# Turning the gathered rows of an expert loop on VectorE in place of TensorE

**Trace summary.** How to read it: one execution, slowest core, us unless ns; L and a number is a source line. 1 busy time by engine, 2 the same in 40 slices (tenths; PEclk the granted TensorE clock), 3 DMA queues, 4 the chain that set the end, 5 groups by cost and what they waited for, 6 DMA issues and landing times. The chain is left out here.

```text
span 2022.2 us, 26516 instructions
## 1 busy us (share of the span) xinstructions
PE 1949.2 (96%) x8550; PEld 974.8 (48%) x8550; DVE 748.4 (37%) x1957; ACT 407.9 (20%) x905; POOL 393.0 (19%) x385
## 2 busy tenths in 40 slices
PE   8998999999999999998999999999999999999997
PEld 4453544444444444444447666554444444444443
DVE  4863442222222222245443775352222222222227
ACT  3113111111111111111002775021111111111111
POOL 0003001111111111100111998200111111111110
PEclk9999999999999999998999999999999999999999
DMA  7266957999999999977500000965999999999977
GB/s 245 60 135 244 364 206 310 398 414 400 414 398 383 398 398 404 403 312 318 116 35 1 1 2 23 418 240 218 389 401 407 411 412 390 401 408 417 380 317 326
DMA packets 118833, 602.57 MB, mean 298 GB/s; under 512 B 38668, under 2 KB 42764, under 8 KB 80496
## 3 DMA queue, kind: packets, MB, share of 16 engines
q1 hardware_dynamic: 91120, 535.72, 67.3%
q0 software_dynamic: 27648, 65.99, 8.3%
HBM read 544.08 MB, written 92.27 MB: 315 GB/s over the span
## 5 line engine op out<-in xcount | busy, mean ns | idle before, releaser
L482 PE MATMUL moe_bank<-moe_weights,moe_xgT 128*128 128x512 f32 x1024 | 462.1, 605 | 16.8 <-DMA moe_weights<-in_ex_weights 16.4
L482 PEld LDWEIGHTS moe_bank<-moe_weights,moe_xgT 128*128 128x128 f32 x1024 | 191.7, 192 | 236.9 <-issue 219.2
L849 DVE TENSOR_TENSOR moe_hid<-moe_sil,moe_bank 128x256 f32<-128x256 f32 x98 | 41.3, 421 | 664.7 <-ACT moe_sil L704 664.7
L352 POOL DMA_INDIRECT y<-moe_xy,moe_rows x94 | 95.0, 1011 | 922.5 <-DVE moe_idx L829 539.4
L515 PE MATMUL moe_bank<-moe_weights,moe_hidT 128*128 128x512 f32 x512 | 230.5, 593 | 0.0
L485 PE MATMUL moe_bank<-moe_weights,moe_xgT 128*64 128x512 f32 x512 | 226.6, 595 | 0.0
L485 PE MATMUL moe_bank<-wide,moe_xgT 128*64 128x512 f32 x512 | 226.6, 595 | 0.0
L704 ACT ACTIVATE moe_sil<-moe_bank 128x256 f32<-128x256 f32 x98 | 37.7, 384 | 663.7 <-PE moe_bank L482 462.4
L857 DVE TENSOR_SCALAR moe_xy<-moe_bank,moe_sgate 128x512 f32<-128x512 f32 x98 | 73.6, 751 | 208.0 <-PE moe_bank L515 138.5
L337 POOL DMA_INDIRECT moe_xy<-h,moe_idx x98 | 100.2, 1022 | 251.6 <-issue 197.3
L515 PEld LDWEIGHTS moe_bank<-moe_weights,moe_hidT 128*128 128x128 f32 x512 | 92.5, 191 | 93.4 <-issue 93.4
(11 more groups left out here) (406 smaller groups left out, 2474.3 us busy)
## 6 DMA issues: line engine op xcount, KB each, us to landing
moe_weights<-in_ex_weights SPq DMA_DIRECT2D x96, 2048.0 KB, 19.6
moe_weights<-in_ex_weights SPq DMA_DIRECT2D x96, 1024.0 KB, 18.2
wide<-in_ex_weights SPq DMA_DIRECT2D x34, 2048.0 KB, 23.3
wide<-in_ex_weights SPq DMA_DIRECT2D x34, 1024.0 KB, 15.2
y<-moe_xy SPq DMA_DIRECT2D x8, 4096.0 KB, 28.2
moe_weights<-y SPq DMA_DIRECT2D x16, 1024.0 KB, 19.3
wide<-y SPq DMA_DIRECT2D x8, 1024.0 KB, 14.2
odd_win<-in_od_w_in_heads SPq DMA_DIRECT2D x1, 4288.0 KB, 20.4
```

What stands on the lines that cost most here:

```text
L352: pool.indirect_dma_start(out=y_dram[:, :], out_offset=IndirectOffsetOnAxis(ap=rows[k][:, 0:1], axis=0), in_=y[k], in_offset=None, bounds_ ...
L482: mm = pe.matmul(bG[:, :], xgT[:, n, :], wgu[j][:, :, n, :], start=(n == 0), stop=(n == KC - 1))
```

**Starting point.**

| | before |
|---|---|
| median of 3 runs | 2026.97 us (2024.21 to 2030.71) |
| span of the profiled execution | 2022.2 us |
| PE busy | 1949.2 us (96%) |
| VectorE (DVE) busy | 748.4 us (37%) |
| ScalarE (ACT) busy | 407.9 us (20%) |
| GpSimd (POOL) busy | 393.0 us (19%) |
| mean DMA rate | 298 GB/s |
| mean granted TensorE clock | 0.988 |

**Reference program.**

```python
def expert_rows(args):
    tok, g, e = args
    xb = x_pad[tok]                      # rows of the tokens of one expert
    h = jax.nn.silu(xb @ w_gate[e]) * (xb @ w_up[e])
    return (h @ w_down[e]) * g[:, None]
...
routed = jnp.zeros((n + 1, d), x.dtype).at[row_tok].add(y_rows.reshape(n_rows, d))[:n]
shared = (jax.nn.silu(xt @ s_gate) * (xt @ s_up)) @ s_down
return (routed + shared).reshape(bsz, seq, d)
```

**Modification.** The rows transposes of TensorE, their PSUM tiles and the two copies go. VectorE turns each gathered tile itself, with 16 transposes of [32 partitions x 256 elements], in blocks of 32x32, straight into SBUF. The block turn permutes the order in which the 1024 elements of a row meet the partitions, and the host stores the gate and up weights in that order. `xgT` becomes three tiles, one for each step of a round; two lie in the space of `g.xT`, which is free after the shared expert's gate-up. Lists, one-hot tiles and gathers are made four steps ahead in place of three, with one more of each ahead of the loop.

```diff
-NBP = NBT + 2
+NBP = NBT + 3
+QP = P // 4
...
-        xgT = s.sb("xgT", [P, KC, P])
+        own_xgT = s.sb("xgT", [P, KC, P])
...
+        xgT = [flat_xT[:, k * KC * P:(k + 1) * KC * P].rearrange("p (k t) -> p k t", k=KC) for k in range(STEPS - 1)] + [own_xgT[:, :, :]]
...
             def gather_next(t, k):
                 b = step_no(t, k)
-                pool.wait_ge(idx_ready, b + STEPS + 1)
-                pool.wait_ge(xT_done, b + 1)
-                gather(b + STEPS, k)
+                pool.wait_ge(idx_ready, b + STEPS + 2)
+                pool.wait_ge(xgT_ready, b + 2)
+                gather(b + STEPS + 1, (k + 1) % STEPS)
...
+            gather_next(-1, STEPS - 2)
             gather_next(-1, STEPS - 1)
             send(-1, STEPS - 1)
...
-            def rows_transposes(t, k):
-                b = step_no(t, k)
-                pe.wait_ge(gathered[k], 16 * uses(t, k) + 16)
-                if begun(b):
-                    pe.wait_ge(xT_a, b)
-                    pe.wait_ge(xT_v, b)
-                for n in range(KC):
-                    mm = pe.transpose(bX[n // 4][:, (n % 4) * P:(n % 4 + 1) * P],
-                                      xg[k].rearrange("t (k c) -> t c k", c=KC)[:, n, :], c["ident"])
-                mm.then_inc(xT_done, 1)
...
             def gate_up(t, k):
...
-                pe.wait_ge(xT_a, b + 1)
-                pe.wait_ge(xT_v, b + 1)
+                pe.wait_ge(xgT_ready, b + 1)
...
             gate_up(-1, 2)
-            rows_transposes(0, 0)
             pe.wait_ge(sh_hidT_ready, NT)
             hidden_transposes(-1, 2)
             slot_list(0, 2)
             gate_up(0, 0)
-            rows_transposes(0, 1)
+            slot_list(1, 0)
             pe.wait_ge(acc_ready, NT)
             down(-1, 2)
             for t, last in rounds(pe):
                 for k in range(STEPS):
                     hidden_transposes(t, k)
                     if not last:
-                        slot_list(t + 1, k)
+                        slot_list(*later(t, k, STEPS + 1))
                     if not last or k + 1 < STEPS:
                         gate_up(*later(t, k, 1))
-                    if not last or k + 2 < STEPS:
-                        rows_transposes(*later(t, k, 2))
                     down(t, k)
...
+            def turn_rows(t, k, first=0, end=16):
+
+                b = step_no(t, k)
+                if first == 0:
+                    dve.wait_ge(gathered[k], 16 * uses(t, k) + 16)
+                    if begun(uses(t, k)):
+                        dve.wait_ge(gu_done, b - STEPS + 1)
+                    elif k < STEPS - 1:
+                        dve.wait_ge(sh_gu_done, NT)
+                for n in range(first, end):
+                    a, q = n // 4, n % 4
+                    last = dve.transpose(xgT[k][QP * q:QP * q + QP, :, QP * a:QP * a + QP],
+                                         xg[k][QP * a:QP * a + QP, KC * QP * q:KC * QP * (q + 1)].rearrange("t (c j) -> t c j", j=QP))
+                if end == 16:
+                    last.then_inc(xgT_ready, 1)
...
             shared_hidden(3)
-            copy_rows(-1, 2)
+            turn_rows(-1, 2)
             shared_sum(2)
             shared_sum(3)
             hidden(-1, 2)
-            copy_rows(0, 0)
+            turn_rows(0, 0)
             keep(0, 0)
             take_list(0, 2)
             hidden(0, 0)
-            copy_rows(0, 1)
+            turn_rows(0, 1)
             one_hot(1, 0)
+            take_list(1, 0)
+            one_hot(1, 1)
             scale(-1, 2)
             for t, last in rounds(dve):
                 for k in range(STEPS):
                     if not last or k + 1 < STEPS:
                         keep(*later(t, k, 1))
                     if not last:
-                        take_list(t + 1, k)
+                        take_list(*later(t, k, STEPS + 1))
+                    if not last or k + 2 < STEPS:
+                        turn_rows(*later(t, k, 2))
                     if not last or k + 1 < STEPS:
                         hidden(*later(t, k, 1))
-                    if not last or k + 2 < STEPS:
-                        copy_rows(*later(t, k, 2))
                     if not last:
-                        one_hot(*later(t + 1, k, 1))
+                        one_hot(*later(t, k, STEPS + 2))
...
-    parts = [w[k].reshape(layers, experts, P, -1) for k in ("ex_w_gate", "ex_w_up", "ex_w_down")]
+    rows = lambda m: m.reshape(layers, experts, 4, KC, QP, DE).transpose(0, 1, 2, 4, 3, 5).reshape(layers, experts, P, KC * DE)
+    parts = [rows(w["ex_w_gate"]), rows(w["ex_w_up"]), w["ex_w_down"].reshape(layers, experts, P, HC * D)]
```

More of the change, by code:

```diff
@@ L131, in moe_layer @@
                   xy[:, 0:2, :], xy[:, 2:4, :], two_rows(weights, 6), two_rows(weights, 7)]
-        place = xgT
+        place = own_xgT
         tok = s.sb("tok", [P, 2])
@@ L138, in moe_layer @@
         posT, selT, gateT = [early[0:E, 6 * NT * E + q * SEQ:6 * NT * E + (q + 1) * SEQ] for q in range(3)]
-        flat_xgT = xgT[:].rearrange("p k t -> p (k t)")
+        flat_xgT = own_xgT[:].rearrange("p k t -> p (k t)")
         rw = flat_xgT[:, 0:KC * E].rearrange("p (c e) -> p c e", c=KC)
@@ L176, in moe_layer @@
         hot_ready, list_done, idx_ready, listed_ready = s.sem("hot_ready"), s.sem("list_done"), s.sem("idx_ready"), s.sem("listed_ready")
-        kept, xT_done, cleared = s.sem("kept"), s.sem("xT_done"), s.sem("cleared")
+        kept, xgT_ready, cleared = s.sem("kept"), s.sem("xgT_ready"), s.sem("cleared")
         gathered = [s.sem(f"gathered{k}") for k in range(STEPS)]
         scattered = [s.sem(f"scattered{k}") for k in range(STEPS)]
-        xT_a, xT_v = s.sem("xT_copied_act"), s.sem("xT_copied_dve")
         gu_done, silu_ready, hid_ready = s.sem("gu_done"), s.sem("silu_ready"), s.sem("hid_ready")
@@ L279, in _ @@
                 if last:
-                    sp.wait_ge(xT_done, b + STEPS)
+                    sp.wait_ge(gu_done, b + STEPS - 1)
+                    sp.sem_inc(loading, 1)
+                    sp.wait_ge(xgT_ready, b + STEPS)
+                    sp.sem_inc(loading, 1)
+                    sp.wait_ge(gathered[0], 16 * uses(t, 0) + 32)
                     sp.sem_inc(loading, 1)
@@ L481, in gate_up @@
                     if not paired(t, k):
-                        mm = pe.matmul(bG[:, :], xgT[:, n, :], wgu[j][:, :, n, :], start=(n == 0), stop=(n == KC - 1))
+                        mm = pe.matmul(bG[:, :], xgT[k][:, n, :], wgu[j][:, :, n, :], start=(n == 0), stop=(n == KC - 1))
                     else:
                         for h in range(2):
-                            mm = pe.matmul(bG[HP * h:HP * h + HP, :], xgT[:, n, HP * h:HP * h + HP], wgu[2 + h][:, :, n, :],
+                            mm = pe.matmul(bG[HP * h:HP * h + HP, :], xgT[k][:, n, HP * h:HP * h + HP], wgu[2 + h][:, :, n, :],
                                            start=(n == 0), stop=(n == KC - 1))
@@ L618, in _ @@
             shared_gate_up(3, 0, 8)
-            rows_transposes(-1, 2)
             shared_down(2)
@@ L693, in shared_copy_hidden @@
                 act.activation(hidT[:].rearrange("p c t -> p (c t)"), bH[:, 0:DE], ACT.Copy).then_inc(sh_hidT_ready, 1)
-            def copy_rows(t, k):
-                act.wait_ge(xT_done, step_no(t, k) + 1)
-                act.activation(xgT[:, 0:4, :].rearrange("p k t -> p (k t)"), bX[0][:, :], ACT.Copy).then_inc(xT_a, 1)
             def silu(t, k):
@@ L838, in keep @@
                 dve.tensor_copy(sgate[k][:], listed[k][:, 2:3]).then_inc(kept, 1)
-            def copy_rows(t, k):
-                dve.wait_ge(xT_done, step_no(t, k) + 1)
-                dve.tensor_copy(xgT[:, 4:8, :].rearrange("p k t -> p (k t)"), bX[1][:, :]).then_inc(xT_v, 1)
+            def turn_rows(t, k, first=0, end=16):
[12 more added lines that the diff above has]
+                    last.then_inc(xgT_ready, 1)
             def hidden(t, k):
@@ L1138 @@
 NCH = SEQ // LC
-QP, NQ = P // 4, (TAPS + 1) // 4
+NQ = (TAPS + 1) // 4
 HQ = SEQ + 4 * (NQ - 1)
```

**Predicted.** TensorE, 98% busy in the expert loop, was taken as first limit, DMA 2% behind. Loop -30 us, ahead of it +26 and last steps -6 gave -10 us, 2017 us; predicted 2016 us, range 1985 to 2045.

**Effect.** Change in run time: +1.9%.

| | before | after |
|---|---|---|
| median | 2028.84 us (2024.21 to 2031.33, 4 runs) | 2065.36 us (2063.18 to 2069.51, 4 runs) |
| span of the profiled execution | 2022.2 us | 2063.3 us |
| PE busy | 1949.2 us (96%) | 1906.5 us (92%) |
| VectorE (DVE) busy | 748.4 us (37%) | 1372.8 us (67%) |
| ScalarE (ACT) busy | 407.9 us (20%) | 349.6 us (17%) |

The changed kernel is slower: the ratio is 1.0192, with a 95% interval of 1.017 to 1.0214 (the two medians alone give 1.018). TensorE has 43 us less to do, and the time is 36.5 us longer.

A forecast was written before the change was run, and what follows sets the result against it.

The forecast's parts named there:

- VectorE can carry the turning in the loop: Expert loop: sixteen turns cost VectorE at most 6.7 us a step beside 2.2 us of other work, and fit beside gate-up matmuls.
- What the loop gives back: Expert loop: transposes leaving TensorE save 30 us in all, from 22 up to about 45, limited by what DMA hands out.
- What the part ahead of the loop costs: Ahead of each layer's loop: late turns cost some 16 us a layer less 3 us of transposes, 26 us in all.
- the three waits: Ahead of the loop: a late first turn (3 us), gate-up (0,0) behind 6 us of turning, step (1,0)'s list matmuls behind the next.
- Most of the delay shows in the end: Ahead of the loop: DMA has slack but waits for slots to come free, so most of the 26 us shows.
- -30 + 26 - 6: Whole kernel: -30 us in the loop, +26 ahead of it, -6 in the last steps (about 3 a layer); sum -10 us.
- The way to end slower that the prediction priced: Loop: a turn takes 0.65 us, not 0.42; VectorE needs over 12.5 us a step, about 2085 us; any slower result 0.3.

**Why the prediction was wrong.**

The main cause of the 36.5 us is not in the loop. It is the three turns that VectorE makes ahead of it, in each layer. There every turn of 7.2 us stands in a row with work that TensorE waits for. With those three tiles put back on TensorE, and all turns of the loop left on VectorE, the kernel took 2022.5 us against 2030.2 of the kernel before; with the three tiles alone on VectorE it took 2071.9. So by the medians that part costs 42 to 43 us, where the prediction had 26, and the rest of the change gives back 6.5 to 8, where it had 36.

- **VectorE can carry the turning in the loop: right, the size nearly so.** At most 6.7 us a step were forecast for 16 turns; it was 7.2 (436 ns each, one starting 448 ns after the other). They end before the hidden product is needed. With half the gate-up loads left out, TensorE was busy in all of 450 us and a step took 10.74 us.
- **What the loop gives back: wrong.** This is the first step that failed. The prediction took the DMA engines' busy share of 98% for a reserve of 2%, saw room for a higher rate, and put 30 us on it. The rate was 402 GB/s before, 404 after and 402 with the first tiles on TensorE, whatever TensorE asked for; there was no reserve. The transposes were worth 0.85 us a step where DMA didn't bound (40.6 us over the 48 steps of layer one, with half the gate-up loads left out), and not the 1.1 us of their busy time, as what follows on TensorE starts some 0.9 us after they do. With all loads they were worth 0.14 us a step (6.9 us), and 0.07 (3.2 us) with the three first tiles on TensorE. The rest turned into waits for weights, 57.2 us in place of 16.4, and into slower matmuls behind those waits: the gate-up matmuls took 630 ns in place of 605, with the same count. It isn't the turning beside them that slows them, for with half the gate-up loads left out they took 597 ns in both kernels. Two counts were off without moving the sum by more than 2 us: the loops hold 96 steps and not 94, and a whole step of the kernel before took 11.88 us, so TensorE's work in one can't have been 11.95.
- **What the part ahead of the loop costs: the right mechanism, half its size.** The prediction named the three waits and gave them 26 us in two layers. The scaling of step (-1, 2), the last work ahead of the loop, came 25.5 us later in layer one. From the last down matmuls of layer one to that same place in layer two 27.3 us were added (539.1 in place of 511.8), but 2.0 of them lie in the mixer between; so it is 25 us a layer, 51 in all. The waits were 5.8, 1.0, 6.4 and 8.7 us, 20.7 more than the 1.2 us of before, where 16 were forecast; the second and third turn, of 7.2 us each and not 6, make 2.4 of the 4.7 us between them, and the first, which brought 4.5 us where 3 were allowed, makes 1.5. What was left out altogether is the clock. TensorE stood still for 6 to 9 us three times, and the matmuls behind each wait ran slower by 3.0, 2.4 and 1.8 us, 7.2 us a layer. 20.7 + 7.2, less some 2.7 us for three sets of rows transposes (0.9 us each from their start to that of the next matmuls), is 25.2 of the 25.5 us.
- **Most of the delay shows in the end: right, and it was the point on which the sum hung.** A delay ahead of the loop delays the weight loads. In 290 to 345 us DMA moved 9.0 MB less, which is 22 us at 404 GB/s, and a loop that is bound by DMA can't make that up. Only the rest is made up: against the kernel with the three tiles back on TensorE, the changed one was 26.3 us behind where layer one's loop starts and 22.5 us behind at its last down matmuls.
- **The sum.** -30 + 26 - 6 was forecast. In the two profiled executions it was +51 ahead of the loops and -10 for all else (41.1 us between the spans, less 51), where -36 was forecast for loops and ends together. The 42 to 43 us of the medians are less than 51 because they hold what the loops make up of the delay, and because executions differ by a few us.
- **The way to end slower that the prediction priced**, a turn so slow that VectorE bounds the loop, did not occur. The kernel got slower by a term that stood in the sum on the right side, at half its size, while the terms against it were three to four times too large. That both misses went the same way made the forecast 49 us too short.

The granted clock shows the slow matmuls from another side. It was 1.00 before and 0.75 after in 290 to 345 us, so part of that stretch ran at the lower of the two levels, 1.2 GHz in place of 2.4. The windows of the changed kernel's three slow groups have 0.54, 0.74 and 0.68 (the third number from the end):

```profile
299.40:306.00 6.60, 6.54 (x9) 2.76 (x10) 0.00 (x0) 0.00 (x0) 0.00 (x0) 0.54 0.00 0
321.00:330.50 9.50, 9.45 (x16) 3.89 (x16) 0.55 (x5) 0.00 (x0) 0.99 (x1) 0.74 0.17 47
339.40:345.00 5.60, 5.60 (x16) 2.57 (x17) 1.12 (x5) 0.07 (x1) 0.99 (x1) 0.68 0.24 67
```

It fell in the loop too, behind a wait for weights of the changed kernel, to 0.81 in 619.3 to 628.2 us (timeline; the second line is the same matmuls without a wait):

```profile
619.35 8.82 PE L476 MATMUL moe_bank<-moe_weights,xT 128*128 128x512 f32 x16 [4.30 <-DMA moe_weights<-in_ex_weights]
...
632.13 7.11 PE L476 MATMUL moe_bank<-moe_weights,xT 128*128 128x512 f32 x16
```

The Trainium skill, "TensorE: Matmul & The Clock Gate", section "HAM oscillation — how this bites in real kernels", tells of this pattern: a wait for data lets the array fall to half its clock, so that the next burst starts slow. The rows here agree, 8.82 us against 7.11. Ahead of the loop this cost 7.2 us a layer. In the loop it should cost little of its own, as DMA bounds it, but no run separates that.

The chain that ended last in the changed kernel has weight loads as its links in the middle of a loop (start us, us, what), and that is what a loop bound by DMA looks like; loads of `moe_weights` are 11% of the chain there and 6% in the kernel before:

```profile
1697.22 23.77 DMA moe_weights<-in_ex_weights
1721.11 9.25 PE moe_bank L476 x16
1737.61 18.89 DMA moe_weights<-in_ex_weights
1756.61 7.13 PE moe_bank L476 x16
1770.99 23.54 DMA moe_weights<-in_ex_weights
```

What stays open is what holds the rate at 402 to 404 GB/s. The Trainium skill, "DMA: Bandwidth & Descriptors", section "Where 436 GB/s comes from", gives 435 GB/s as the ceiling of the ports into SBUF. The traces agree in so far as no slice of 11 us in 400 to 850 us is above 433 GB/s. The same section has the HBM side bind loads from HBM at about 358 GB/s a core; here the measurement decides, for 402 to 404 GB/s were held over 450 us. Whether the rest is lost to gathers and scatters was not tried.

**What to carry to other kernels.**

Where two engines are each near their limit, the busy share of the second is no reserve: run the loop with half its loads, before and after, and the gain that is hidden shows at once (here 40.6 us a loop against 6.9). Work moved to an idle engine is free only where that engine runs beside the busy one; look at the first passes of a pipeline, where the engines still work in turn, and keep the old way there if the new one is longer. A stall costs more than its length: here 21 us of waits a layer brought 7 us of slower matmuls with them, and of the 25 us that this came to some 22 were left at the end of the loop, as the loads behind them were late.

**What was not expected of the hardware.**

- A VectorE turn of 32 partitions x 256 float32 elements in 32x32 blocks takes 436 ns, and sixteen in a row 7.17 us, as against 421 ns for a two-input product of 128x256 with one input in PSUM. It takes the same when its 256 elements are one stretch or eight stretches of 32 that lie 128 apart.
- With the full loads the kernel before lost 14 us in layer one's loop against half of them, while its waits for weights add up to 16.4 us in both layers; the gate-up matmuls took a mean of 607 ns with all the loads and 597 with half of them, in 400 to 850 us.
